# Expert blocks of 32 rows in four column groups for layer 1, and another slot for the late load in both layers

### Which function is being tuned?

```python
D_MODEL, N_EXPERTS, TOP_K, D_EXPERT = 1024, 64, 6, 256

def moe_ffn(t, w_router, router_bias, w_eg, w_eu, w_ed, w_sg, w_su, w_sd):
    ...
    _, e_idx = lax.top_k(jnp.where(e_mask, sel, -jnp.inf), TOP_K)
    w = jnp.take_along_axis(scores, e_idx, axis=-1)
    w = w / jnp.sum(w, axis=-1, keepdims=True) * ROUTED_SCALE
    # tokens are sorted by expert, each expert's rows padded to whole blocks
    ...
        hb = jax.nn.silu(xb @ w_eg[e]) * (xb @ w_eu[e])
        return hb @ w_ed[e]
    ...
    shared = (jax.nn.silu(t @ w_sg) * (t @ w_su)) @ w_sd
    return shared + routed
```

### Which lines change?

In layer 1 a round is one turn: the block size is 32 rows, and `gate_up` and `down` issue matmuls of all four slots, each in 32 of the 128 columns. Tokens, transposed tokens and outputs have one buffer in place of two there. Layer 0 keeps its two half-turns and its 64 rows. In both layers the physical slots are renumbered (`eslot`), so that the slot that is loaded last belongs to expert 3 of a round, and `wreg` serves a round's experts 2 and 3. The loads of layer 1 that use `wreg` wait for layer 0's last `down`, where they waited for the one before the last.

```diff
-def most_rounds(tokens):
-
-    return NE // NSLOT + tokens * TOPK // SLOTS
+def turns_of(layer):
+
+    return 2 if layer < DEPTH - 1 else 1
+
+
+def most_rounds(layer):
+
+    tokens = TOK if layer < DEPTH - 1 else SEQ
+    return NE // NSLOT + tokens * TOPK * NSLOT // (turns_of(layer) * P)
...
         slot = [wreg[:, 0:SLOTW], wreg[:, SLOTW:2 * SLOTW], qkreg[:, :], vreg[:, :]]
+        eslot = [slot[i] for i in (2, 3, 0, 1)]
...
+                nh = turns_of(l)
+                wide = NSLOT // nh
+                rows_ = P // wide
...
                     for k in range(KO):
-                        for i in range(2):
-                            last = mm(bank[2 + h][i * SLOTS:(i + 1) * SLOTS, :].rearrange("p (a n) -> p a n", a=2),
-                                      xT[:, k, i * SLOTS:(i + 1) * SLOTS], w[i][:, :, k, :], start=(k == 0), stop=(k == KO - 1))
+                        for i in range(wide):
+                            last = mm(bank[2 + h][i * rows_:(i + 1) * rows_, :].rearrange("p (a n) -> p a n", a=2),
+                                      xT[:, k, i * rows_:(i + 1) * rows_], w[i][:, :, k, :], start=(k == 0), stop=(k == KO - 1))
...
                 def round_of(g):
-                    for h in range(2):
-                        q = g * 2 + h
+                    for h in range(nh):
+                        q = g * nh + h
                         gate_up(q, h, g)
-                        tokens_T(q + 1, (h + 1) % 2)
+                        tokens_T(q + 1, (h + 1) % nh)
                         hidden_T(q)
                         down(q, h, g)
...
-                        sp.wait_ge(sem(f"down{l - 1}"), ng_before * 2 - 1)
+                        sp.wait_ge(sem(f"down{l - 1}"), ng_before * turns_of(l - 1))
...
                 product(sp, ("m", l, 1, nt - 1))
-                gates(0, 0)
-                downs(0, 0)
+                gates(2, 2)
+                downs(2, 2)
                 sp.wait_ge(sem(f"h2_{l}"), nt)
-                for j in (2, 3):
+                for j in (0, 1):
                     gates(j, j)
                     downs(j, j)
                 product(sp, ("sd", l, nt - 1, 1))
-                gates(1, 1)
-                downs(1, 1)
+                gates(3, 3)
+                downs(3, 3)
...
-                        sp.wait_ge(sem(f"gate_up{l}"), g * 2 + h - 1)
-                        for i in range(2):
-                            gates(e[i] % SKIP, 2 * h + i, e[i] < SKIP)
-                        sp.wait_ge(sem(f"down{l}"), g * 2 + h - 1)
-                        for i in range(2):
-                            downs(e[i] % SKIP, 2 * h + i, e[i] < SKIP)
+                        sp.wait_ge(sem(f"gate_up{l}"), (g - 1) * nh + h + 1)
+                        for i in range(wide):
+                            gates(e[i] % SKIP, wide * h + i, e[i] < SKIP)
+                        sp.wait_ge(sem(f"down{l}"), (g - 1) * nh + h + 1)
+                        for i in range(wide):
+                            downs(e[i] % SKIP, wide * h + i, e[i] < SKIP)
...
-                K = ntok // SLOTS - 1
-                link(TS(small[0:NE, 200:200 + K], row[0:NE, 1:1 + K], float(SLOTS), small[0:NE, 1:2], ALU.mult, ALU.is_lt))
+                K = ntok // rows_ - 1
+                link(TS(small[0:NE, 200:200 + K], row[0:NE, 1:1 + K], float(rows_), small[0:NE, 1:2], ALU.mult, ALU.is_lt))
```

More of the change, by code:

```diff
@@ L24 @@
 LOWRANK = 16
-SLOTS = 64
 SLOTW = 3 * KO * DE
@@ L42, in lam_init @@
     return 0.8 - 0.6 * math.exp(-0.3 * layer)
-def most_rounds(tokens):
-    return NE // NSLOT + tokens * TOPK // SLOTS
+def turns_of(layer):
[3 more added lines that the diff above has]
+    return NE // NSLOT + tokens * TOPK * NSLOT // (turns_of(layer) * P)
+ROUNDS = max(most_rounds(layer) for layer in range(DEPTH))
 AHEAD = 3
@@ L111, in shape_constants @@
     c["turn1"] = (t // NSLOT + 1).astype(f)
-    at = np.arange(NSLOT * most_rounds(TOK))[None, :]
+    at = np.arange(NSLOT * ROUNDS)[None, :]
     c["grid"] = np.where(t % NSLOT == at % NSLOT, at // NSLOT, -1).astype(f)
@@ L179, in hybrid_block @@
         small = tmp[:, 3448:4096]
-        idx = sb("idx", 2 * most_rounds(TOK) + AHEAD, u32)
-        dst = sb("dst", 2 * most_rounds(TOK), u32)
+        idx = sb("idx", 2 * ROUNDS + AHEAD, u32)
+        dst = sb("dst", 2 * ROUNDS, u32)
         idxb = sb("idxb", 2, u32)
@@ L185, in hybrid_block @@
         gi8 = sb("gi8", TILES * 8, u32)
-        tab = sb("tab", NSLOT * most_rounds(TOK), i32, parts=1)
+        tab = sb("tab", NSLOT * ROUNDS, i32, parts=1)
         ngt = sb("ngt", 1, i32, parts=1)
@@ L791, in _ @@
                 shared_gate_up(1, 0)
-                nr = most_rounds(ntok)
-                npr = min(P, 2 * nr + AHEAD)
+                nr = most_rounds(l)
+                nh = turns_of(l)
+                wide = NSLOT // nh
+                rows_ = P // wide
+                npr = min(P, nh * (nr + 1) + 1)
                 xcol = small[0:NE, 0:1]
@@ L833, in tokens_T @@
                 def tokens_T(q, par):
-                    ge(pe, sem(f"gathered{l}_{par}"), (q + 2 - par) * 8)
+                    ge(pe, sem(f"gathered{l}_{par}"), (q + nh - par) * (16 // nh))
                     ge(pe, sem(f"xT_copied{l}"), q)
@@ L844, in gate_up @@
                 def gate_up(q, h, g):
-                    for i in range(2):
-                        pe.wait_ge(sem(f"gate_up_loaded{l}_{2 * h + i}"), (g + 1) * 32)
+                    for i in range(wide):
+                        pe.wait_ge(sem(f"gate_up_loaded{l}_{wide * h + i}"), (g + 1) * 32)
                     ge(pe, sem(f"xT_copied{l}"), q + 1)
-                    w = [slot[2 * h + i][:, 0:4096].rearrange("p (a k n) -> p a k n", a=2, k=KO) for i in range(2)]
+                    w = [eslot[wide * h + i][:, 0:4096].rearrange("p (a k n) -> p a k n", a=2, k=KO) for i in range(wide)]
                     xT = xTb[h].rearrange("p (k s) -> p k s", k=KO)
                     for k in range(KO):
-                        for i in range(2):
-                            last = mm(bank[2 + h][i * SLOTS:(i + 1) * SLOTS, :].rearrange("p (a n) -> p a n", a=2),
-                                      xT[:, k, i * SLOTS:(i + 1) * SLOTS], w[i][:, :, k, :], start=(k == 0), stop=(k == KO - 1))
+                        for i in range(wide):
+                            last = mm(bank[2 + h][i * rows_:(i + 1) * rows_, :].rearrange("p (a n) -> p a n", a=2),
+                                      xT[:, k, i * rows_:(i + 1) * rows_], w[i][:, :, k, :], start=(k == 0), stop=(k == KO - 1))
                     last.then_inc(sem(f"gate_up{l}"), 1)
@@ L864, in down @@
                 def down(q, h, g):
-                    for i in range(2):
-                        pe.wait_ge(sem(f"down_loaded{l}_{2 * h + i}"), (g + 1) * 16)
+                    for i in range(wide):
+                        pe.wait_ge(sem(f"down_loaded{l}_{wide * h + i}"), (g + 1) * 16)
                     ge(pe, sem(f"hidT_copied{l}"), q + 1)
@@ L869, in down @@
                     ge(pe, sem(f"y1_out{l}"), q)
-                    w = [slot[2 * h + i][:, 4096:6144].rearrange("p (m n) -> p m n", m=2) for i in range(2)]
+                    w = [eslot[wide * h + i][:, 4096:6144].rearrange("p (m n) -> p m n", m=2) for i in range(wide)]
                     for m in range(2):
                         for half in range(2):
-                            for i in range(2):
-                                last = mm(bank[6 + half][i * SLOTS:(i + 1) * SLOTS, :],
-                                          hidTb[:, m * P + i * SLOTS:m * P + (i + 1) * SLOTS],
+                            for i in range(wide):
+                                last = mm(bank[6 + half][i * rows_:(i + 1) * rows_, :],
+                                          hidTb[:, m * P + i * rows_:m * P + (i + 1) * rows_],
                                           w[i][:, m, half * 512:(half + 1) * 512], start=(m == 0), stop=(m == 1))
@@ L890, in _ @@
                     round_of(g)
-                pe.wait_ge(sem(f"y0_out{l}"), ng * 2)
-                pe.wait_ge(sem(f"y1_out{l}"), ng * 2)
-                pe.wait_ge(sem(f"xT_copied{l}"), ng * 2 + 1)
+                pe.wait_ge(sem(f"y0_out{l}"), ng * nh)
+                pe.wait_ge(sem(f"y1_out{l}"), ng * nh)
+                pe.wait_ge(sem(f"xT_copied{l}"), ng * nh + 1)
                 for s in streams(l):
@@ L988, in gates @@
                     for at, w in ((0, w_exp_gate), (2048, w_exp_up)):
-                        sp.dma_start(slot[j][:, at:at + 2048], w[l, bass.ds(e, 1)].rearrange("o (p k) n -> p (o k n)", k=KO), cond=cond)\
+                        sp.dma_start(eslot[j][:, at:at + 2048], w[l, bass.ds(e, 1)].rearrange("o (p k) n -> p (o k n)", k=KO), cond=cond)\
                             .then_inc(sem(f"gate_up_loaded{l}_{j}"), 16)
                 def downs(e, j, cond=None):
-                    sp.dma_start(slot[j][:, 4096:6144].rearrange("p (m n) -> p m n", m=2),
```

(70 more changed lines are left out.)

### What does the profiler show before the change?

How to read it: one execution, slowest core, us unless ns; L and a number is a source line. 1 busy time by engine, 2 the same in 40 slices (tenths; PEclk the granted TensorE clock), 3 DMA queues, 4 the chain that set the end, 5 groups by cost and what they waited for, 6 DMA issues and landing times.

```text
span 2141.4 us, 23453 instructions
## 1 busy us (share of the span) xinstructions
PE 1771.7 (83%) x8328; PEld 890.5 (42%) x8328; DVE 500.4 (23%) x1112; ACT 455.6 (21%) x862; POOL 185.3 (9%) x310
## 2 busy tenths in 40 slices
PE   5999987889888998888787499968788878788783
PEld 2444653455433443333333255545533333333331
DVE  1001354534501110101001701364500000001014
ACT  2301233643111111111111411144211111111111
POOL 0000000000011111111111000000011111111110
PEclk9999988998999999999999699979889999999997
DMA  9212544806189999999996412100589999999963
GB/s 350 99 39 79 198 157 159 314 11 259 40 343 408 369 417 418 380 415 410 417 371 261 165 57 101 41 0 31 232 320 417 414 410 401 407 392 367 416 269 138
DMA packets 142362, 561.76 MB, mean 262 GB/s; under 512 B 23578, under 2 KB 24292, under 8 KB 107108
## 3 DMA queue, kind: packets, MB, share of 16 engines
q1 hardware_dynamic: 119828, 520.08, 61.2%
q0 software_dynamic: 22464, 40.94, 5.1%
q10 hardware_dynamic: 16, 0.00, 0.0%
HBM read 610.23 MB, written 41.94 MB: 305 GB/s over the span
## 4 chain that ended last, share of the span: by engine, by line
PE 59%; DMA 25%; DVE 6%; issue 4%; ACT 4%; SPq 2%; POOLq 0%; DVEq 0%; POOL 0%; ACTq 0%
DMA wreg<-in_w_exp_up 21%; PE bank L853 19%; PE bank L425 7%; PE bank L431 7%; PE bank L874 5%; PE bank L740 4%; PE bank L764 2%; DMA wreg<-in_w_mod 2%; PE bank L401 2%; SPq L989 2%; DVE areg L1811 1%; PE bank L841 1%; PE bank L839 1%; DMA wreg<-in_w_in 1%; PE bank L526 1%
## 5 line engine op out<-in xcount | busy, mean ns | idle before, releaser
L853 PE MATMUL bank<-wreg,hreg 128*64 128x512 f32 x1152 | 276.4, 635 | 62.0 <-DMA wreg<-in_w_exp_up 60.8
L853 PE MATMUL bank<-qkreg,hreg 128*64 128x512 f32 x576 | 277.8, 639 | 57.2 <-issue 57.2
L853 PE MATMUL bank<-vreg,hreg 128*64 128x512 f32 x576 | 278.3, 640 | 0.0
L853 PEld LDWEIGHTS bank<-wreg,hreg 128*64 128x64 f32 x1152 | 92.6, 147 | 242.5 <-issue 242.5
L1766 DVE TENSOR_TENSOR tmp<-tmp,bank 128x256 f32<-128x256 f32 x72 | 30.4, 422 | 669.4 <-ACT tmp L1300 669.4
L853 PEld LDWEIGHTS bank<-qkreg,hreg 128*64 128x64 f32 x576 | 82.5, 147 | 232.1 <-issue 232.1
L1300 ACT ACTIVATE tmp<-bank 128x256 f32<-128x256 f32 x72 | 27.7, 384 | 622.9 <-PE bank L853 622.9
L425 PE MATMUL bank<-hreg,wreg 128*128 128x512 f32 (+2 forms) x416 | 159.8, 543 | 0.0
L431 PE MATMUL bank<-wreg,hreg 128*128 128x512 f32 (+1 forms) x384 | 157.0, 568 | 1.6 <-DMA wreg<-in_w_in 1.6
L874 PE MATMUL bank<-wreg,tmp 128*64 128x512 f32 x576 | 131.5, 597 | 24.0 <-issue 22.7
L874 PE MATMUL bank<-qkreg,tmp 128*64 128x512 f32 x288 | 130.2, 595 | 24.5 <-issue 24.5
(11 more groups left out here) (260 smaller groups left out, 2063.4 us busy)
## 6 DMA issues: line engine op xcount, KB each, us to landing
wreg<-in_w_exp_gate SPq DMA_DIRECT2D x72, 1024.0 KB
wreg<-in_w_exp_up SPq DMA_DIRECT2D x72, 1024.0 KB
wreg<-in_w_exp_down SPq DMA_DIRECT2D x72, 1024.0 KB
wreg<-in_w_mod SPq DMA_DIRECT2D x22, 2048.0 KB, 9.1
qkreg<-in_w_exp_gate SPq DMA_DIRECT2D x36, 1024.0 KB
qkreg<-in_w_exp_up SPq DMA_DIRECT2D x36, 1024.0 KB
qkreg<-in_w_exp_down SPq DMA_DIRECT2D x36, 1024.0 KB
vreg<-in_w_exp_gate SPq DMA_DIRECT2D x36, 1024.0 KB
```

The lines of the kernel that those rows point to most:

```text
L853: last = mm(bank[2 + h][i * SLOTS:(i + 1) * SLOTS, :].rearrange("p (a n) -> p a n", a=2), xT[:, k, i * SLOTS:(i + 1) * SLOTS], w[i][:, :, ...
```

### How long did it take before?

| | |
|---|---|
| median of 3 runs | 2149.31 us (2146.35 to 2151.72) |
| profiled execution, its own time | 2143.25 us |
| its span | 2141.4 us |
| PE busy | 1771.7 us (83%) |
| DVE busy | 500.4 us (23%) |
| ACT busy | 455.6 us (21%) |
| POOL busy | 185.3 us (9%) |
| moved by DMA | 561.76 MB, mean 262 GB/s |
| chain that ended last | PE 59%, DMA 25%, DVE 6%, issue 4%, ACT 4% |

### Faster or slower?

The edit cost 5.7% of the run time.

The changed kernel takes 2266.57 us (median of 4, 2261.92 to 2275.35) against 2149.15 us before (4 runs too): slower by about 117 us. The ratio on record is 1.0567, 95% interval 1.0541 to 1.0593; these two medians alone give 1.0546. The profiled execution took 2275.35 us, its span is 2273.5 us, against 2141.4; it was the longest of the four.

The account below looks back on a forecast made before the run. Weight loading was taken as the bound, TensorE close behind. Layer 1's loop was to take 588 us against 537 (+51), slot gain and loss about cancelling, perhaps 5 us off the tail: 2195 us, 8 in 10 between 2152 and 2240.

Parts of the forecast that it names:

- the sum for layer 1's loop: Layer 1's loop: gate loads, token rows, uncovered waits and both ends add to 588 us, against 537 before.
- the number of rounds: Layer 1: 17 rounds before, an estimated 21 with 32-row blocks at a mean of 24 rows per expert.
- The open link per round: Layer 1: next gates wait for gate_up's end, covered only by down loads; 11 us a round, 20 times.
- gate and up loads: Layer 1's loop: 60 loads of gate and up weights at 5.2 us each.
- token rows: Layer 1's loop: moving token rows takes 31 us of the loop.
- the ends: Layer 1's loop: both ends together take 25 us.
- The 5 us that were to come off the tail: Tail, where PE worked 39 us after the loads had ended: 5 us may be saved.
- Four column groups at the pace of two: Layer 1: four column groups take the 7.09 us that two take, halving PE work per round; nothing waits for that.
- The slots: Late slot gains about 5 us in layer 0; later release of wreg for layer 1's first loads loses about as much.
- The other side: Layer 1: few experts overflow, 18 rounds suffice and the shorter tail pays: 2140 us; chance of faster 0.11.

### Why it came out slower, and by more than forecast

The direction was right and the size was not: forecast were 2195 us (2152 to 2240), measured 2266.57. Two terms of the sum for layer 1's loop were too small: the number of rounds and the price of one.

**The main cause** is that blocks of 32 rows raise layer 1's rounds from 17 to 24, and that a round has a price beside its bytes: the round without new loads took 13.2 us. With the single turn kept but the rows above 32 per expert left out, which leaves 16 rounds and the same 64 experts to load, the kernel took 2145.4 us, 121 us less than the changed one and level with the kernel before (2145.5 us beside it). That is about 15 us for each of the 8 rounds.

**What binds the loop.** The prediction called it bound by weight loads, with TensorE close behind. That held for the kernel before (DMA share 0.99 at 403 GB/s while its loads ran), not for the changed loop: there the DMA share is 0.77, TensorE is busy 53%, and what sets the time is the chain of loads, `gate_up` and the next loads. The prediction's sum had this chain in it.

**The number of rounds.** The prediction read 17 rounds before (right) and estimated 21 after, from a mean of 24 rows an expert. The trace has 24. This is the first step that failed. By the prediction's own link of 11 us a round, three more are 33 us. Nothing in the page before gives the rounds for 32 rows; that a single expert stood above 64 rows, 2.7 times the mean, was a sign of how uneven they are.

**The open link per round.** The prediction saw the mechanism: the next gate and up loads go out only when `gate_up` has ended, and only the down loads cover that. It put this link at 11 us, and that is the second step that failed. Measured, 22 rounds took 623.6 us with 59 new experts; less 59 x 5.2 us for gate and up loads and 22 x 1.3 for token rows (31 us for the loop, 1536 rows of 4 KB in and out at 403 GB/s, spread over 24 rounds) that leaves 13.1 us each, 2.1 more than forecast and some 48 us over the 23 rounds whose loads the loop issues. In one round of three new experts `gate_up` was 9.3 us, the next load was issued 0.5 us later and full rate came back 1.9 us after that, 11.6 in all; where the other 1.5 us of the mean go stays open. The DMA engines stood nearly still for 6 us of that round. With half of `gate_up` taken out, the kernel fell to 2186.4 us, 80 less, so this work is on the path.

**The sum.** The loop was forecast at 588 us and took 651.7, 64 more. The two steps make 81 of it; the other terms came out 17 smaller (gate and up loads of 59 experts for 60, 29 us of token rows for 31, and 15 us for the ends, without the last round's link, where 25 were put). Of the whole miss of 71.6 us that leaves 8 outside the loop, where the slots alone cost 7. The 5 us that were to come off the tail were not measured by themselves.

**Four column groups at the pace of two.** Right at full clock: a step of four matmuls side by side takes 0.43 us, as one of two did. The whole `gate_up` took 9.3 us and not the 7.09 of before, as it starts slowly after a long wait (5 steps of 0.85 us). The Trainium skill, in TensorEngine Tiling (Array Packing), section Theoretical Speedup, gives up to 4x for a small dimension of 32 or less; the trace agrees in so far as four tiles take the time of two. It bought nothing against the kernel before, where 60.8 of the 62.0 us that TensorE idled ahead of the `wreg` matmuls ended with a load, and at 24 rounds it only made the loss smaller: with 32-row blocks in two half-turns the kernel took 2292.6 us, 26 more than in the single turn.

**The slots.** The prediction set a gain of 5 us against a loss of as much. The gain was 4 us (14.7 us from the late load to the loop's first, 18.8 before), the loss more: at the layer boundary the store and the read back of expert rows took 21.6 us instead of 10.8, as 6 MB of input weights now run beside and ahead of them. With the slots changed alone the kernel took 2152.9 us against 2145.5, 7 slower.

**The other side** in the prediction, 18 rounds and 2140 us, did not come about, and no run has 18 rounds. With 16 rounds the single turn measured 2145.4 us; two more at about 15 us each would make some 2175, by this estimate. Even at 16 rounds it is not the better form: the kernel before with the rows above 64 per expert left out, which has two half-turns and 16 rounds, took 2124.3 us. Of these 21 us the slots are 7 and the loop 8; the rest was not taken apart.

### What carries over to other kernels?

Before a block size is halved, count the blocks with the real routing, by the fullest queue and not by the mean: padding saved on TensorE is paid in rounds, and a round costs its latency even where no byte is loaded. A loop over single buffers that works all of them at once has to wait between the end of its use and the refill. Two alternating halves hid that here as long as every turn had loads (16 rounds: 517.9 us for 525.7, at twice the TensorE time); with 24 rounds, many of them short of loads, their TensorE time was the floor and the single turn was the shorter one (651.7 for 677.0). When a low-priority load is moved later, look at what it then stands in front of.

### What did the runs show of the hardware?

Loads that were issued at 1865.25 us, to DMA engines that stood still, were back at full rate only near 1867, almost 2 us later. In this loop a round pays this whenever the engines have run dry before `gate_up` ends.

The granted clock fell where PE was made less busy: 0.94 in the loop before, 0.75 after. After 15.7 us of waiting, the first `gate_up` steps took 0.85 us each, the lower level of 1.2 GHz, and 0.43 us later on, which is 2.4 GHz; 9.3 us in all. In the kernel before the same number of steps took 7.09 us at 0.43 each, so by this estimate the slow start costs 2.2 us of the link. The round without new loads, in which PE hardly waited, had a clock of 1.00. The Trainium skill says in TensorE: Matmul & The Clock Gate, Part 1 (The HAM clock gate), that the throttled clock is the default and activity releases it, and by these rows the trace agrees. In the run with 16 rounds of one turn the clock was as low (0.75) and the loop 126 us shorter, so the low clock does not by itself make the loop long.
